# A two-layer hybrid trunk: norm roots moved from PSUM to SBUF, and the S5 table build moved inside the feed-forward loop

## The chip, the cores and the metric

One core of one Trainium2 chip runs the whole program in one launch. The metric is the device time of one execution in microseconds. The kernel before was run three times: 3224.44, 3228.87 and 3231.27 us, median 3228.87. One of these executions was profiled.

The core has TensorE (PE, with its weight loads as PEld), VectorE (DVE), ScalarE (ACT), GpSimd (POOL), and SyncE (SP), whose queue carries the weight stream. Each runs its own instructions in order, and they meet by semaphores.

## The reference, cut to what matters

```python
D_MODEL, SEQ, N_META, D_FF = 1024, 1024, 16, 2816     # 1040 tokens with the meta tokens

def rms_norm(x, w):
    xf = x.astype(jnp.float32)
    y = xf * lax.rsqrt(jnp.mean(xf * xf, axis=-1, keepdims=True) + EPS)
    return (y * w.astype(jnp.float32)).astype(x.dtype)

def swiglu_ffn(x, w_gate, w_up, w_down):
    return (jax.nn.silu(x @ w_gate) * (x @ w_up)) @ w_down

for i in range(DEPTH):                                # DEPTH = 2
    hn = rms_norm(h, norm_mix_pre[i])
    if i % 2 == 0:
        m = deltanet_stickbreak_mixer(hn, ...)        # layer 0
    else:
        m = s5_mixer(hn, ...)                         # layer 1
    h = h + rms_norm(m.astype(h.dtype), norm_mix_post[i])
    hn = rms_norm(h, norm_ffn_pre[i])
    f = swiglu_ffn(hn, ffn_w_gate[i], ffn_w_up[i], ffn_w_down[i])
    h = h + rms_norm(f, norm_ffn_post[i])
return h[:, N_META:]
```

The S5 mixer of layer 1 needs tables that depend on parameters alone: powers of the complex step, the input and output weights with them, and the short convolution kernel `k` between the steps of a block. The kernel builds them during the feed-forward part of layer 0.

## The kernel before, in words

**Layout.** Activations lie feature-major: 128 partitions by 8 tiles (KT) by 1040 tokens. Tokens are cut in three (CUTS: 352, 344, 344). Every weight slab (128 x 1024) is loaded by SP into `stage`, and GpSimd splits it into a high and a low part (L576, L580), so that a product is three matmuls: high by high, low by high, high by low (L604, L605, L606). Activations are split in the same way by ScalarE (high) and VectorE (low).

**Norms.** Between the big products stand norms r = 0 to 4; 0 is the first of the trunk, 1 stands behind the output projection w_out, 2 behind the feed-forward of layer 0, 3 behind the GLU, 4 is the last. For r = 1 to 3 each cut c has two roots: m = 0 is the norm of the branch (post) before it is added to the residual, m = 1 the norm of the residual (pre) for the next product. A root is a chain over engines. ScalarE squares 8 tiles in two halves (`norm_square`, L1135). TensorE sums them with a matrix of ones into bank 7 (`norm_sum`, L662). ScalarE takes the logarithm (L1143) and the exponential of minus one half of it (L1145), both in place in bank 7 (`norm_root`); each function needs its own table, loaded ahead of it. VectorE scales the 8 tiles with the root (`norm_post`, L1720, then the residual addition L1725; `norm_pre`, L1735). For m = 1 ScalarE then makes the high part (L1160) and VectorE the low part (`norm_low`, L1743), which counts up `x_ready`; the next product waits for that. Because bank 7 is read by VectorE, TensorE waits with the next sum for `nm_normed` or `nm_resid`. The order of all of it is written by hand in each engine's program, between the groups of the products.

**Feed-forward.** `ffn` runs 11 turns (PAIRS). In each, `hidden(i, c, f)` makes gate and up of half f of cut c, 48 matmuls; steps st = 2c + f on ScalarE and VectorE turn them into activations: silu (L1494), the product on VectorE (L2063), the high part (L1498), the low part (L2066). `down(i, c)` then adds to the accumulator through three banks, with VectorE's `add_down` (L2076).

**The table build.** In the layer-0 loop, eight turns also build one S5 tile each. VectorE runs `build_in` behind step 0, `build_out` behind step 1, `build_phases` behind step 2 and `build_k` (L2193) behind step 5. TensorE transposes the two halves of the input weights into bank 7 (`build_turn`, L673) behind hidden(i, 1, 0) and hidden(i, 1, 1), and ScalarE copies each out (`build_win`, L1512), which counts up `s5_win`. Each transpose waits for the copy before it, since there is one bank. `build_k` on TensorE (L681, L682) writes the same bank and waits for both copies:

```python
def build_turn(m, part):
    ...
    pe.wait_ge(s5["win"], 2 * m + part + 1)
...
def build_k(m):
    pe.wait_ge(s5["win"], 2 * m + 3)
```

Of the kernel before, what the change touches and what calls it, by code (L numbers as in the profile page):

```python
# [22 lines left out]
ACT = mybir.ActivationFunctionType  # L23

P = 128
N_META, SEQ, D = 16, 1024, 1024
T = N_META + SEQ
KT = D // P
# [7 lines left out]
CUTS = [(0, 352), (352, 344), (696, 344)]  # L36
HALF_CUTS = [(0, 176), (176, 176), (352, 172), (524, 172), (696, 172), (868, 172)]
CW = 352
# [127 lines left out]


def norm_views(carve, at):
    return {"h": [carve(at + KT * CW * i, KT, CW) for i in range(2)], "sq": carve(at + 2 * KT * CW, KT, CW)}


def conv_views(carve):
# [133 lines left out]
def trunk(nc, xT, wstream, small_in, const_in, s5_in, outT):  # L306
    with ExitStack() as ctx:
# [70 lines left out]
        nm_log = sem("nm_log")  # L378
        nm_root = sem("nm_root")
        nm_resid = sem("nm_resid")  # L380
        nm_normed = sem("nm_normed")
# [41 lines left out]
        nv = norm_views(carve, A1)  # L423
# [173 lines left out]
        def _(pe):  # L597
# [49 lines left out]
            def norm_sum(r, c, m):  # L647


                n = CUTS[c][1]  # L650
                e = norm_event(r, c, m)
                if r == 0 and c:
                    pe.wait_ge(nm_normed, c)
                elif r == 4 and c:
                    pe.wait_ge(nm_resid, 3 * (r - 1) + c)
                elif r and not m:
                    pe.wait_ge(nm_normed, 3 * r + c)
                for k in range(KT):
                    if k % 4 == 0:

                        pe.wait_ge(nm_square, 2 * e + k // 4 + 1)
                    last = mm(norm_sums[:, 0:n], ones, nv["sq"][:, k, 0:n], start=(k == 0), stop=(k == KT - 1))  # L662
                last.then_inc(nm_sum, 1)
# [3 lines left out]
            def build_turn(m, part):  # L667

                if part == 0:
                    pe.wait_ge(s5["m"], m + 1)  # L670
                pe.wait_ge(s5["win"], 2 * m + part + 1)
                for q in range(QP):
                    last = pe.transpose(bank[7][:, q * P:q * P + P], zb["m"][part][:, q, :], ident)  # L673
                last.then_inc(s5["win_t"], 1)
# [10 lines left out]
            def ffn(layer, r):  # L685
# [46 lines left out]
                with pe.Fori(1, end - 1) as i:  # L732
                    for c in range(3):
                        hidden(i, c, 0)
                        if layer == 0 and c == 1:
                            build_turn(i - 1, 0)
                        hidden(i, c, 1)
                        if layer == 0 and c == 1:
                            build_turn(i - 1, 1)
                    if layer == 0:  # L740
                        build_k(i - 1)
                    for c in range(3):
                        down(i, c)
                pair(end - 1)
# [356 lines left out]
        def _(act):  # L1101
# [35 lines left out]
            def norm_root(r, c, m):  # L1137

                n = CUTS[c][1]
                e = norm_event(r, c, m)  # L1140
                rs = norm_sums[:, 0:n]
                act.wait_ge(nm_sum, e + 1)
                A(rs, rs, ACT.Ln, scale=1.0 / D, bias=eps_col).then_inc(nm_log, 1)  # L1143
                act.wait_ge(nm_log, e + 1)
                A(rs, rs, ACT.Exp, scale=-0.5).then_inc(nm_root, 1)  # L1145

# [336 lines left out]
            def ffn(layer, r):  # L1483
# [50 lines left out]
                if layer == 0:  # L1534
# [5 lines left out]
                    with act.Fori(1, end - 1) as i:  # L1540
                        for st in range(6):
                            step(i, st)
                            if st in (2, 3):
                                build_win(i - 1, st - 2)
                        store_build(i - 1)
                        load_tab(i)
                    for st in range(3):
# [153 lines left out]
        def _(dve):  # L1701
# [7 lines left out]
            def norm_scale(r, c, m):  # L1709

                dve.wait_ge(nm_root, norm_event(r, c, m) + 1)
                return norm_sums[:, 0:CUTS[c][1]]

            def norm_post(r, c):

# [661 lines left out]
```

## Time and profile before

| | us |
|---|---|
| median of three runs | 3228.87 |
| the profiled execution, its own time | 3224.44 |
| its span, first to last instruction | 3222.7 |
| TensorE busy | 2870.7 (89%) |
| VectorE busy | 1250.6 (39%) |
| ScalarE busy | 698.0 (22%) |
| GpSimd busy | 948.5 (29%) |

Busy times don't add up to the span, since the engines work side by side. A busy TensorE is not one at its peak: a matmul of 344 columns shows 0.32 us, but the next starts 0.16 us later, so a stall is read from one start to the next. PEclk is the clock that TensorE was granted: 1.00 is 2.4 GHz, 0.50 is 1.2 GHz.

### The profile page before, as it was taken

To read this page: it belongs to the slowest core of one execution; us is meant where nothing else is said; L and a number is where in the kernel's file an instruction comes from. 1 tells how busy PE (TensorE), PEld (TensorE's weight loads), DVE (VectorE), ACT (ScalarE), POOL (GpSimd) and SP (SyncE) were. 2 spreads that over 40 slices of the span, in tenths; PEclk is the share of its full clock that TensorE was granted. 3 is DMA by queue.
4 is the path that set the end of the run, shared out by engine and by line. 5 is a ranking of instruction groups with operands and counts; after the bars stand their busy time and mean duration, and the time that the engine had idled before them with its cause. 6 is when DMAs were issued, how large, how long until landed. Compare 5 with 4: busy or idle time off the path is not lost.

```text
span 3222.7 us, 44723 instructions
## 1 busy us (share of the span) xinstructions
PE 2870.7 (89%) x17885; PEld 2733.7 (85%) x17885; DVE 1250.6 (39%) x2090; ACT 698.0 (22%) x1183; POOL 948.5 (29%) x390
## 2 busy tenths in 40 slices
PE   3999987875899999999999988457999999999996
PEld 2999976765678899999999978347989999999996
DVE  1665135553541444445543340361044222332234
ACT  3222134342543400000110142121052000000002
POOL 2343400000004344343334223102443334534330
PEclk8999989897999999999999989678999999999998
DMA  5122520001111222222213123793122111111102
GB/s 165 67 85 102 113 79 26 26 26 47 40 36 58 92 65 100 67 73 73 67 67 110 41 81 82 183 213 93 59 93 86 46 39 44 54 46 46 45 27 70
DMA packets 175487, 236.31 MB, mean 73 GB/s; under 512 B 56480, under 2 KB 140960, under 8 KB 173088
## 3 DMA queue, kind: packets, MB, share of 16 engines
q1 hardware_dynamic: 66064, 133.42, 14.0%
q10 hardware_dynamic: 109328, 101.54, 10.1%
q8 instruction: 70, 1.15, 0.1%
q14 instruction: 25, 0.20, 0.0%
HBM read 172.37 MB, written 62.55 MB: 73 GB/s over the span
## 4 chain that ended last, share of the span: by engine, by line
issue 34%; PE 30%; POOL 12%; DVE 9%; DMA 6%; ACT 4%; ACTq 2%; SPq 1%; POOLq 0%; DVEq 0%
POOL w_hi L576 8%; PE psum L604 5%; PE psum L605 5%; PE psum L606 5%; POOL w_lo L580 4%; DMA stage<-wstream 4%; PE psum L662 3%; DVE area L1796 2%; PE psum L848 2%; PE psum L981 2%; PE psum L840 1%; PE psum L953 1%; DVE area L1720 1%; DVE area L1725 1%; DMA area<-xT 1%
## 5 line engine op out<-in xcount | busy, mean ns | idle before, releaser
L604 PE MATMUL psum<-x_hi,w_hi 128*128 128x344 f32 (+2 forms) x3600 | 1165.1, 324 | 54.7 <-DVE x_lo L1743 26.9
L605 PE MATMUL psum<-x_lo,w_hi 128*128 128x344 f32 (+2 forms) x3600 | 1158.7, 322 | 0.0
L606 PE MATMUL psum<-x_hi,w_lo 128*128 128x344 f32 (+2 forms) x3600 | 1153.8, 320 | 0.0
L576 POOL TENSOR_TENSOR w_hi<-stage,const 128x1024 fp32r<-128x1024 f32 x193 | 470.0, 2435 | 2169.0 <-PE psum L606 2145.6
L604 PEld LDWEIGHTS psum<-x_hi,w_hi 128*128 128x128 f32 x3600 | 680.8, 189 | 62.7 <-DVE x_lo L1743 26.7
L605 PEld LDWEIGHTS psum<-x_lo,w_hi 128*128 128x128 f32 x3600 | 679.9, 189 | 1.9
L606 PEld LDWEIGHTS psum<-x_hi,w_lo 128*128 128x128 f32 x3600 | 681.0, 189 | 0.0
L580 POOL TENSOR_TENSOR w_lo<-stage,w_hi 128x1024 fp32r<-128x1024 f32 x193 | 482.6, 2500 | 15.1
L604 PE MATMUL psum<-act_hi,w_hi 128*128 128x344 f32 (+1 forms) x1056 | 347.3, 329 | 22.1 <-DVE area L2076 16.7
L606 PE MATMUL psum<-act_hi,w_lo 128*128 128x344 f32 (+1 forms) x1056 | 341.9, 324 | 0.0
L605 PE MATMUL psum<-act_lo,w_hi 128*128 128x344 f32 (+1 forms) x1056 | 341.0, 323 | 0.0
L1494 ACT ACTIVATE area<-psum 128x352 f32<-128x352 f32 (+1 forms) x132 | 60.7, 460 | 1227.9 <-PE psum L606 1227.8
L2063 DVE TENSOR_TENSOR area<-area,psum 128x352 f32<-128x352 f32 (+1 forms) x132 | 68.0, 515 | 659.9 <-ACT area L1494 659.9
L2076 DVE TENSOR_TENSOR area<-area,psum 128x344 f32<-128x344 f32 (+1 forms) x480 | 244.4, 514 | 193.3 <-PE psum L606 190.8
L604 PEld LDWEIGHTS psum<-act_hi,w_hi 128*128 128x128 f32 x1056 | 201.3, 191 | 28.0 <-DVE area L2076 21.4
L605 PEld LDWEIGHTS psum<-act_lo,w_hi 128*128 128x128 f32 x1056 | 203.1, 192 | 0.1
L606 PEld LDWEIGHTS psum<-act_hi,w_lo 128*128 128x128 f32 x1056 | 201.2, 191 | 0.0
L662 PE MATMUL psum<-area,const 128*128 128x344 f32 (+1 forms) x384 | 123.1, 476 | 63.2 <-ACT area L1135 54.1
L1804 DVE TENSOR_TENSOR area<-area 128x512 f32<-128x512 f32 (+6 forms) x298 | 159.0, 587 | 31.8 <-ACT area L1260 23.9
L662 PEld LDWEIGHTS psum<-area,const 128*128 128x128 f32 x384 | 75.2, 199 | 102.7 <-issue 57.3
L2066 DVE TENSOR_TENSOR act_lo<-area,act_hi 128x352 fp32r<-128x352 f32 (+1 forms) x132 | 101.9, 772 | 78.2 <-ACT act_hi L1498 78.2
L1735 DVE SCALAR_TENSOR_TENSOR area<-area,small,psum 128x344 f32<-128x344 f32 (+1 forms) x96 | 47.7, 570 | 129.8 <-ACT psum L1145 129.8
(212 smaller groups left out, 2400.0 us busy)
## 6 DMA issues: line engine op xcount, KB each, us to landing
stage<-wstream SPq DMA_DIRECT2D x193, 512.0 KB, 3.5
s_set<-area ACTq DMA_DIRECT2D x8, 1860.0 KB, 8.0
proj<-area ACTq DMA_DIRECT2D x28, 520.0 KB, 2.6
area<-proj ACTq DMA_DIRECT2D x40, 256.0 KB, 4.3
resid<-area ACTq DMA_DIRECT2D x6, 1376.0 KB, 6.1
area<-resid ACTq DMA_DIRECT2D x6, 1376.0 KB, 8.4
area<-proj ACTq DMA_DIRECT2D x12, 520.0 KB, 5.1
area<-xT ACTq DMA_DIRECT2D x4, 1376.0 KB, 8.7
```

What stands on the lines that cost most here:

```text
L576: pool.tensor_tensor(per_block(w_hi[:, slot, :]), per_block(stage[:, h, :]), all_ones, ALU.mult).then_inc(high_split, 1)
L580: pool.tensor_tensor(w_lo[:, slot, :], stage[:, h, :], w_hi[:, slot, :].bitcast(F32), ALU.subtract).then_inc(split_done, 1)
L604: mm(out[:, 0:n], w_hi[:, slot, wk], hi[:, xk, a:a + n], start=first, stop=False)
L605: mm(out[:, 0:n], w_hi[:, slot, wk], lo[:, xk, a:a + n], start=False, stop=False)
L606: return mm(out[:, 0:n], w_lo[:, slot, wk], hi[:, xk, a:a + n], start=False, stop=last)
L662: last = mm(norm_sums[:, 0:n], ones, nv["sq"][:, k, 0:n], start=(k == 0), stop=(k == KT - 1))
L848: last = mm(B[1][:, hs], v[s]["u"][:, hs], v[s]["t2"][:, hs], start=True, stop=True)
L981: last = mm(bank[6 + g % 2][:, 0:nq], sv["vt"][hd % 2][0:w, j * P:j * P + P], sv["wt"][g % 2][0:w, j, 0:nq], start=(j == 0), stop=(j == i))
L1804: tt = lambda o, a, b, op: ch(V.tensor_tensor(o, a, b, op))
L2063: V.tensor_tensor(f[st % 2][:, 0:n], gate[st % 2][:, 0:n], bank[2 * (st % 2) + 1][:, 0:n], mul).then_inc(act_f32, 1)
L2066: V.tensor_tensor(act_lo[:, st % 2, a:a + n], f[st % 2][:, 0:n], act_hi[:, st % 2, a:a + n].bitcast(F32), sub).then_inc(act_ready, 1)
L2076: last = V.tensor_copy(o, src) if first else V.tensor_tensor(o, o, src, add)
```

## The change

1. The logarithm now reads bank 7 and writes one of two new buffers in SBUF (`rs`, one for each m); the exponential works in place there, and VectorE reads the root from there.
2. TensorE's `norm_sum` waits for the logarithm of the root before (`nm_log`) instead of for VectorE. ScalarE's `norm_root` waits until VectorE has read that buffer's previous content (`nm_normed` or `nm_resid`).
3. In the layer-0 loop TensorE's `build_k` moves from behind hidden(i, 2, 1) to between hidden(i, 2, 0) and hidden(i, 2, 1).
4. ScalarE's two `build_win` copies move from behind steps 2 and 3 to behind steps 3 and 4.

```diff
 def norm_views(carve, at):
-    return {"h": [carve(at + KT * CW * i, KT, CW) for i in range(2)], "sq": carve(at + 2 * KT * CW, KT, CW)}
+    return {"h": [carve(at + KT * CW * i, KT, CW) for i in range(2)], "sq": carve(at + 2 * KT * CW, KT, CW),
+            "rs": [carve(at + 3 * KT * CW + CW * i, CW) for i in range(2)]}
...
                 n = CUTS[c][1]
                 e = norm_event(r, c, m)
-                if r == 0 and c:
-                    pe.wait_ge(nm_normed, c)
-                elif r == 4 and c:
-                    pe.wait_ge(nm_resid, 3 * (r - 1) + c)
-                elif r and not m:
-                    pe.wait_ge(nm_normed, 3 * r + c)
+                if e:
+                    pe.wait_ge(nm_log, e)
...
                         if layer == 0 and c == 1:
                             build_turn(i - 1, 0)
+                        if layer == 0 and c == 2:
+                            build_k(i - 1)
                         hidden(i, c, 1)
                         if layer == 0 and c == 1:
                             build_turn(i - 1, 1)
-                    if layer == 0:
-                        build_k(i - 1)
                     for c in range(3):
                         down(i, c)
...
-                rs = norm_sums[:, 0:n]
+                rs = nv["rs"][m][:, 0:n]
+                if m and 3 * r + c:
+                    act.wait_ge(nm_normed, 3 * r + c)
+                elif not m and 3 * (r - 1) + c:
+                    act.wait_ge(nm_resid, 3 * (r - 1) + c)
                 act.wait_ge(nm_sum, e + 1)
-                A(rs, rs, ACT.Ln, scale=1.0 / D, bias=eps_col).then_inc(nm_log, 1)
+                A(rs, norm_sums[:, 0:n], ACT.Ln, scale=1.0 / D, bias=eps_col).then_inc(nm_log, 1)
...
                             step(i, st)
-                            if st in (2, 3):
-                                build_win(i - 1, st - 2)
+                            if st in (3, 4):
+                                build_win(i - 1, st - 3)
...
                 dve.wait_ge(nm_root, norm_event(r, c, m) + 1)
-                return norm_sums[:, 0:CUTS[c][1]]
+                return nv["rs"][m][:, 0:CUTS[c][1]]
```

Below are the places where the order of instructions moves. ScalarE in the layer-0 loop, from the end of step 2 on, before; `area<-psum 128x344` is silu, `act_hi<-area` the high part, `area<-psum 128x512` the copy of bank 7:

```order
L1498 ACTIVATE act_hi<-area 128x344 [waits down_done]
L1509 ISA
L1511 ISA [waits s5_win_t]
L1512 ACTIVATE area<-psum 128x512 [waits s5_set_stored]
L1494 ACTIVATE area<-psum 128x344 [waits act_f32,gu_done]
L1495 REGISTER_ALU
L1498 ACTIVATE act_hi<-area 128x344 [waits down_done,act_f32]
L1509 REGISTER_ALU
L1512 ACTIVATE area<-psum 128x512 [waits s5_win_t]
```

And in the changed kernel, from the same step on (its lines are one further down):

```order
L1499 ACTIVATE act_hi<-area 128x344 [waits down_done]
L1495 ACTIVATE area<-psum 128x344 [waits act_f32,gu_done]
L1496 REGISTER_ALU
L1499 ACTIVATE act_hi<-area 128x344 [waits down_done,act_f32]
L1510 ISA
L1512 ISA [waits s5_win_t]
L1513 ACTIVATE area<-psum 128x512 [waits s5_set_stored]
L1495 ACTIVATE area<-psum 128x344 [waits act_f32,gu_done]
L1496 REGISTER_ALU
L1498 REGISTER_ALU [waits act_f32]
L1499 ACTIVATE act_hi<-area 128x344 [waits down_done]
L1510 REGISTER_ALU
```

The first copy of the bank now stands behind step 3, whose silu waits for gu_done; the second follows one step later in the same way.

TensorE in the changed kernel, behind the last matmul of hidden(i, 2, 0); `psum<-area 128x32` are the k products:

```order
L607 MATMUL psum<-x_hi,w_lo 128x344
L675 REGISTER_ALU
L678 MATMUL psum<-area 128x32 [waits s5_win]
L679 MATMUL psum<-area 128x32
...
L692 REGISTER_ALU [waits split_done]
L605 MATMUL psum<-x_hi,w_hi 128x344 [waits act_f32]
```

Before, the eight k products with their s5_win wait stood behind the last matmul of hidden(i, 2, 1), ahead of the first of `down`.

ScalarE at the root (1, 0, 1), before: the load of the logarithm's table, the logarithm, the load of the exponential's table, the exponential:

```order
L1455 ACTIVATE area<-psum 128x344 [waits group_done]
L1143 ACT_TABLE_LOAD
L1143 ACTIVATE psum<-psum,sb_eps 128x352 [waits nm_sum]
L1145 ACT_TABLE_LOAD
L1145 ACTIVATE psum<-psum 128x352 [waits nm_log]
```

And in the changed kernel:

```order
L1456 ACTIVATE area<-psum 128x344 [waits group_done]
L1144 ACT_TABLE_LOAD [waits nm_sum]
L1144 ACTIVATE area<-psum,sb_eps 128x352 [waits nm_normed]
L1146 ACT_TABLE_LOAD
L1146 ACTIVATE area<-area 128x352 [waits nm_log]
```

The wait for the sum has moved from the logarithm onto the table load ahead of it. It is so in 22 of the 24 roots; the two whose added wait would be for zero, (0, 0, 1) and (1, 0, 0), keep the old form.

## Rows read from the trace of the kernel before

**Rows 1.** The page: the engines' shares, TensorE's 40 slices and the granted clock.

```profile
PE 2870.7 (89%) x17885; PEld 2733.7 (85%) x17885; DVE 1250.6 (39%) x2090; ACT 698.0 (22%) x1183; POOL 948.5 (29%) x390
...
PE   3999987875899999999999988457999999999996
...
PEclk8999989897999999999999989678999999999998
```

**Rows 2.** Busy time by stretch: us, engines (instructions), PEclk, DMA share, GB/s.

```profile
1164.00:1235.30 71.30, 71.30 (x460) 71.26 (x459) 33.50 (x63) 6.93 (x15) 29.24 (x13) 1.00 0.23 77
```

**Rows 3.** Timeline of TensorE, layer-0 loop: start, us, engine, line, what.

```profile
1185.57 0.32 PE L606 MATMUL psum<-x_hi,w_lo 128*128 128x344 f32 x1
1185.73 0.60 PE L673 MATMUL psum<-const,area 128*128 128x128 f32 x4
...
1193.72 0.32 PE L604 MATMUL psum<-x_hi,w_hi 128*128 128x344 f32 x1
```

**Rows 4.** Timeline of ScalarE, same loop; in brackets idle time before and releaser.

```profile
1179.48 0.58 ACT L1512 ACTIVATE area<-psum 128x512 f32<-128x512 f32 x1
1185.93 0.46 ACT L1494 ACTIVATE area<-psum 128x344 f32<-128x344 f32 x1 [5.86 <-PE psum L606]
1186.96 0.49 ACT L1498 ACTIVATE act_hi<-area 128x344 fp32r<-128x344 f32 x1 [0.58 <-DVE area L2063]
1187.36 0.58 ACT L1512 ACTIVATE area<-psum 128x512 f32<-128x512 f32 x1
...
1195.04 0.49 ACT L1498 ACTIVATE act_hi<-area 128x344 fp32r<-128x344 f32 x1 [0.66 <-DVE area L2063]
```

**Rows 5.** Timelines: VectorE at the loop's build_k, TensorE at layer 1's down.

```profile
1204.09 0.28 DVE L2193 TENSOR_TENSOR area<-psum,area 128x128 f32<-128x128 f32 x1
1204.62 1.11 DVE L2076 TENSOR_TENSOR area<-area,psum 128x352 f32<-128x352 f32 x2 [0.25 <-DVE area L2193]
...
2466.43 0.43 PE L604 MATMUL psum<-act_hi,w_hi 128*128 128x352 f32 x1 [0.31 <-DVE area L2076]
```

**Rows 6.** TensorE's restarts after stalls, and the stretch behind two.

```profile
262.95 0.43 PE L604 MATMUL psum<-x_hi,w_hi 128*128 128x352 f32 x1 [2.60 <-ACT area L1246]
1818.20 0.43 PE L604 MATMUL psum<-act_hi,w_hi 128*128 128x352 f32 x1 [2.28 <-POOL w_lo L580]
1909.11 0.56 PE L662 MATMUL psum<-area,const 128*128 128x344 f32 x1 [2.58 <-DVE area L1735]
...
262.25:265.66 3.41, 2.71 (x17) 2.71 (x18) 3.31 (x5) 2.50 (x7) 2.92 (x2) 1.00 0.35 145
1818.72:1822.14 3.42, 3.42 (x14) 3.42 (x13) 0.96 (x2) 0.00 (x0) 0.00 (x0) 0.50 0.46 153
```

**Rows 7.** TensorE's restarts at sums and products behind norms.

```profile
46.34 0.94 PE L662 MATMUL psum<-area,const 128*128 128x344 f32 x1 [6.52 <-DVE area L1735]
1113.92 0.65 PE L604 MATMUL psum<-x_hi,w_hi 128*128 128x344 f32 x1 [4.43 <-DVE x_lo L1743]
```

**Rows 8.** Timeline of ScalarE at the root (3, 2, 1).

```profile
2431.26 1.28 ACT L1143 ACT_TABLE_LOAD   x1
2434.34 0.52 ACT L1143 ACTIVATE psum<-psum,sb_eps 128x344 f32<-128x344 f32 x1 [1.80 <-PE psum L662]
2434.88 1.28 ACT L1145 ACT_TABLE_LOAD   x1
2436.18 0.44 ACT L1145 ACTIVATE psum<-psum 128x344 f32<-128x344 f32 x1
```

**Rows 9.** VectorE's scaling with and without GpSimd beside it.

```profile
155.05 2.74 POOL L580 TENSOR_TENSOR w_lo<-stage,w_hi 128x1024 fp32r<-128x1024 f32 x1
155.67 6.11 DVE L1796 SCALAR_TENSOR_TENSOR area<-area,small 128x1040 f32<-128x1040 f32 x3
169.60 4.19 DVE L1796 SCALAR_TENSOR_TENSOR area<-area,small 128x1040 f32<-128x1040 f32 x3 [0.15 <-DVE area L1793]
1068.20 3.96 DVE L1735 SCALAR_TENSOR_TENSOR area<-area,small,psum 128x344 f32<-128x344 f32 x8 [8.68 <-ACT psum L1145]
```

## The prediction

> **What bounds the kernel now.** I read the page first: its span, the engines' shares, then the slices. TensorE is busy for 89% of the span, and the long stretches at 9 with a full clock are the two feed-forward stages [rows 1]. Next I took a stretch of about one iteration of the layer-0 feed-forward loop: 71.30 us, TensorE busy for all 71.30 at granted clock 1.00, VectorE for 33.50 and ScalarE for 6.93 [rows 2]. There is no slack on TensorE there, so a wait that the change gives it is paid in full, and whatever it takes off the other two is worth nothing. Outside the loops TensorE idles in a few places, and the last thing it waits for at each is the norm chain on ScalarE and VectorE [rows 7].
>
> **Part 1, the table build in the layer-0 loop (8 iterations).** Bank 7 holds one transposed half at a time: TensorE may write the second only when ScalarE has copied the first out (L1512), and may run the k products only when the second is copied out (s5_win). Before, the first copy follows step 2 and runs 1179.48 to 1180.06, while TensorE still has the whole group of step 3 to do; its second transpose starts at 1185.73, one pitch of 0.16 us after the last matmul, with no idle [rows 3, 4]. Now ScalarE does step 3 first. Step 3 starts only when that very group is complete (1185.93), and takes activation, VectorE product and the copy to act_hi until 1187.45; the bank copy behind it ends at 1187.94. That is the place where the second copy stands in rows 4, so its duration needs no guess. TensorE can restart at 1187.94 + 0.04 (the step between a releaser's end and the start of what waited, as from the matmul's end at 1185.89 to silu at 1185.93) = 1187.98 instead of 1185.73: 2.25 us lost. The same again one group later: the k products now stand between the two halves of step pair 2, and wait for the copy behind step 4. The act_hi copy of step 4 ends at 1195.53, the bank copy 0.49 later at 1196.02, restart 1196.06, where the next matmul now starts at 1193.72: 2.34 us. Behind the waiting matmul all of TensorE's queue stands. 8 x (2.25 + 2.34) = **36.7 us**. Bounds: 35 (if the restart is instant) to 41 (if a weight load of 0.2 us is exposed each time).
>
> The k products leave the place ahead of `down`, where their 1.7 us let VectorE catch up. The same place in layer 1, which has no builds, idles 0.31 us at 2466.43, about 0.17 over the pitch, waiting for VectorE's first addition. VectorE's build_k stays there and delays that addition by 0.53 us (1204.09 to 1204.62) [rows 5]. 0.17 + 0.53 = 0.70, times 8: **5.6 us** (bounds 0 and 8).
>
> **The clock.** Six stalls of 2.2 to 2.6 us in a dense stream stand in the trace. After four of them (restarts at 1818.20, 1852.54, 1882.33, 3132.96) the granted clock was 0.50, 1.2 GHz, for 3.41 us; after two (262.95, 1909.11) it stayed at 1.00 [rows 6]; three of the restarts and a stretch of either kind stand there. 3.41 us at half rate cost 1.7 us of work, and the 14 matmuls in that stretch instead of some 23 say the same. The 16 new stalls would read as 2.1 to 2.2 us of idle (1185.89 to 1187.98), a little shorter than those that fell, so I take half of them: 8 x 1.7 = **13.7 us**. Bounds: none and all, 0 to 27.
>
> **Part 2, the norm roots.** What it can win is that TensorE's next sum waits for the logarithm alone, not for VectorE's reading of bank 7. That wait ends a TensorE stall at only two places: 46.34 (the squares are ready 2.9 us earlier) and 1909.11 [rows 6, 7]. Elsewhere the squares or x_ready come last, so removing it is worth nothing: the work that sets the time is the chain sum, logarithm, exponential, scaling, residual, squares.
>
> Against it stands the table load. Before, the load of the logarithm's table carries no wait and runs while the sum is being made: 2431.26 to 2432.54, then 1.80 us idle until the sum ends [rows 8]. The added wait pushes the nm_sum wait onto the table load in 22 of 24 roots (the order of instructions on ScalarE shows it), so 1.28 us now come behind the sum, in the chain. By place:
> - Start: 2.9 us earlier by the squares, two loads in the chain: -0.3.
> - After w_out_b: one load ahead of the squares of cut 1 delays the second sum little (0.35), one in the root of (1,1,0), one in the last root before x_ready at 1113.92, with the port contention below: 6.5.
> - End of layer 0 into ssm_in: two loads by the start of hidden(end)'s last sums (2.6), 1.2 more at (2,1,1), 2.4 taken back where the sum at 1909.11 now starts with its squares, so 2.6 to x_ready 8, and one more load to x_ready 9: 3.9.
> - glu_b into layer 1: 1.5 from the first two, 1.3 from the third, 1.3 from the last, the rest contention: 7.5.
> - The end, where nothing overlaps: three loads, 3.8.
>
> **Contention.** VectorE's scaling now reads two tensors from SBUF instead of one and PSUM. With a PSUM operand, eight of them at 1068.20 took 3.96 us although GpSimd was busy throughout. The same instruction kind on two SBUF tensors (L1796): three took 4.19 us alone and 6.11 us with about 2.1 us of a GpSimd split beside them [rows 9]. Four groups of eight run beside GpSimd: the one at 1068.20, the one ahead of it, and their two counterparts behind glu_b. If all of the overlap is paid they get 2 to 5 us longer each; of that I put 2.5 us in the w_out stage and 3 us in the glu stage on the path, since sums already queued on TensorE cover the rest. Part 2 in sum: -0.3 + 6.5 + 3.9 + 7.5 + 3.8 = **21.4 us**. Bounds: 8 (one load per stage, no contention) and 34 (all of it).
>
> The Trainium skill (SBUF — State Buffer, "Who interferes with whom") says that a VectorE instruction with two SBUF inputs and a GpSimd instruction that reads SBUF exclude each other for a whole instruction, the second one blocking. The trace agrees in that about 2.1 us of overlap cost 1.9 us [rows 9]; by that rule the contention would be at the upper end.
>
> The Trainium skill (ScalarE: Activation LUTs, "What ACT_TABLE_LOAD costs") puts a switch at 1283 ns for the load and about 1380 ns more for a drain. The load agrees, the drain doesn't show: the load at 2434.88 is followed by its activation 1.30 us later [rows 8]. By that rule each load moved into the chain would cost 2.66 us, and part 2 would be some 15 us more.
>
> **Sum.** 36.7 + 5.6 + 13.7 + 21.4 = 77.4 us. On the profiled execution (3224.44 around its span of 3222.7) that gives 3301.8. It is the lowest of the three runs; the median is 4.4 above it, so I predict 3306.
>
> **Rivals.**
> - *The clock holds.* The stalls are shorter than every one that fell, and two longer ones did not. Then 63.7 us over the median: 3293. Chance 0.12.
> - *The chain forgives the table loads.* ScalarE might come late to most sums anyway, with its table load behind the sum already, so that only the loop pays: 36.7 + 5.6 + 13.7 = 56 us, 3285. Against it: ScalarE idled 1.80 us before the logarithm in rows 8. Chance 0.07.
> - *Everything is paid.* All 16 stalls drop the clock and the norm term is at its upper end: 41 + 8 + 27 + 34 = 110, 3339. Chance 0.12.
> - *Faster.* The early release of bank 7 is what counts: the waits at 46.34 and 1909.11 shrink by 2.9 and 2.4 us, and TensorE never meets the ScalarE copies in the loop, because a group of 7.95 us is longer than step and copy together. Then 3229 - 5 = 3224. It would need the copy done before the group's end; but step 3 waits for exactly that end (1185.93), and the rival decides for itself only if a loop stall is below 0.3 us. Chance 0.02.
> - *Nothing changes.* The s5_win waits are met as before and the loads cancel the releases: 3229. Chance 0.02.
>
> The forecast itself has 0.65. Leaving out the far end of the heavy case and the last two, the range is 3278 to 3336. A difference below 0.2% (6.5 us) can't be told from none here. Faster 0.02, same 0.02, slower 0.96.
>
> **What would show it.** In the changed profile: TensorE idle ahead of the transposes and of the k products, 16 times some 2.1 us, released by ScalarE's bank copy; that copy behind steps 3 and 4; an iteration of the layer-0 loop of some 78 us instead of 71; slices with clock under 1.00 in the layer-0 loop; logarithm table loads that start after the last L662 matmul, not before; VectorE's scaling over 0.57 us beside GpSimd; and the layer-1 loop unchanged. No idle at the transposes would refute part 1, and idle there without lower clock would put the time near 3293.

## The result and the profile after

| | median (us) | runs | profiled execution, its span |
|---|---|---|---|
| before | 3227.18 | 4, from 3224.44 to 3231.27 | 3224.44, 3222.7 |
| changed | 3341.19 | 4, from 3330.31 to 3347.69 | 3347.99, 3346.2 |

The profiled execution of the changed kernel is a fifth one, the longest. The ratio is 1.0349, with a 95% interval of 1.0319 to 1.0379: the changed kernel is slower by 114 us. I had predicted 3306 and a range of 3278 to 3336. The direction is right, the size is not, and the range does not hold the time.

First the page of the changed kernel, against [rows 1]. Its first row gives each engine's busy time, share and instructions, the next two TensorE's busy share and granted clock in 40 slices, in tenths; the last is the group of VectorE's scalings behind a root, with busy time and mean nanoseconds.

```profile
PE 2918.0 (87%) x17885; PEld 2772.3 (83%) x17885; DVE 1273.1 (38%) x2090; ACT 699.9 (21%) x1183; POOL 944.9 (28%) x390
...
PE   3999987776998999999999987547988999999996
...
PEclk8999988985999999999999998678999999999998
...
L1721 DVE SCALAR_TENSOR_TENSOR area<-area,small 128x344 f32<-128x344 f32 (+1 forms) x96 | 73.6, 839 | 124.9 <-ACT area L1146 124.9
```

The same 17885 matmuls are 47 us longer busy, so part of the loss is clock; the rest of the 123.5 us of span is idle time. A scaling of this group takes 839 ns in the mean; one with nothing in its way takes some 570.

Next the span of the changed kernel cut at the same matmuls as that of the kernel before. Each row is a stretch: its length, each engine's busy time (instructions), the granted clock, DMA. From the top: up to the delta-net, delta-net, stick-breaking, w_out and what leads into layer 0, the layer-0 loop from its first to its last transpose, its end up to the S5 products, S5, and glu with layer 1 and the end.

```profile
0.00:426.64 426.64, 363.67 (x2217) 355.32 (x2217) 162.94 (x239) 100.28 (x153) 154.38 (x66) 0.95 0.35 107
426.64:831.47 404.83, 307.35 (x1907) 266.57 (x1908) 194.19 (x396) 141.15 (x314) 0.00 (x0) 0.82 0.12 34
831.47:965.18 133.71, 126.45 (x785) 97.61 (x785) 78.55 (x109) 78.00 (x181) 0.00 (x0) 0.96 0.07 25
965.18:1207.69 242.51, 217.25 (x1250) 203.75 (x1250) 92.11 (x114) 66.99 (x83) 90.49 (x36) 0.96 0.23 76
1207.69:1768.38 560.69, 521.88 (x3250) 515.48 (x3248) 240.82 (x454) 49.22 (x103) 201.77 (x84) 0.98 0.20 67
1768.38:2135.97 367.59, 306.34 (x1796) 293.13 (x1794) 102.94 (x157) 80.50 (x94) 117.88 (x48) 0.92 0.32 88
2135.97:2274.99 139.02, 78.72 (x640) 66.66 (x640) 87.91 (x118) 27.83 (x27) 0.00 (x0) 0.71 0.81 183
2274.99:3346.20 1071.21, 996.36 (x6052) 973.76 (x6050) 313.63 (x503) 155.88 (x228) 380.39 (x156) 0.97 0.17 55
```

The kernel before, cut in the same way, gives 428.83, 389.39, 133.89, 225.67, 505.91, 359.80, 138.65 and 1040.56; these are its rows for the fourth, the fifth and the last stretch:

```profile
952.11:1177.78 225.67, 215.47 (x1251) 203.22 (x1251) 77.02 (x114) 66.56 (x83) 91.42 (x36) 0.98 0.24 82
1177.78:1683.69 505.91, 505.91 (x3249) 505.65 (x3248) 240.46 (x452) 48.45 (x102) 203.18 (x84) 1.00 0.22 75
2182.14:3222.70 1040.56, 988.90 (x6054) 969.08 (x6050) 296.45 (x503) 155.36 (x228) 381.60 (x156) 0.98 0.17 57
```

The differences are -2.2, +15.4, -0.2, **+16.8**, **+54.8**, **+7.8**, +0.4 and **+30.7**. The four in bold are stages in which the forecast had a loss. The fifth stretch ends at the last transpose, so the rest of the eighth iteration counts in the sixth. The second difference, 15.4 us, lies in a stage that no edit touches.

Inside the layer-0 loop, TensorE's restarts in one iteration, of the changed kernel. The number in brackets is the idle time ahead, with its releaser.

```profile
1217.90 0.55 PE L670 MATMUL psum<-const,area 128*128 128x128 f32 x3 [2.10 <-ACT area L1513]
1228.32 0.41 PE L678 MATMUL psum<-area 128*128 128x32 f32 x2 [2.18 <-ACT area L1513]
1243.38 0.43 PE L605 MATMUL psum<-act_hi,w_hi 128*128 128x352 f32 x1 [0.98 <-DVE area L2077]
```

The windows of one iteration, and of the stretch at half clock in it:

```profile
1215.80:1294.46 78.66, 73.40 (x457) 72.53 (x456) 33.43 (x63) 6.69 (x14) 28.84 (x12) 0.98 0.21 69
1230.59:1234.00 3.41, 3.41 (x14) 3.41 (x13) 0.00 (x0) 0.00 (x0) 3.33 (x3) 0.50 0.42 145
```

All three stalls stand where the forecast put them, and in [rows 2] there was none. The clock falls to half once in each of the eight iterations, after the second stall, for 3.41 us.

At the head of layer 0 stands the thing that I had far too small. The rows are VectorE's, ScalarE's, GpSimd's and TensorE's of the changed kernel, in this order.

```profile
1066.53 16.66 DVE L1721 SCALAR_TENSOR_TENSOR area<-area,small 128x344 f32<-128x344 f32 x8 [4.93 <-ACT area L1146]
1083.22 3.02 DVE L1726 TENSOR_TENSOR area<-area 128x2752 f32<-128x2752 f32 x1
...
1062.85 1.28 ACT L1144 ACT_TABLE_LOAD   x1 [0.15 <-PE psum L659]
1064.15 0.55 ACT L1144 ACTIVATE area<-psum,sb_eps 128x344 f32<-128x344 f32 x1
...
1069.45 2.54 POOL L581 TENSOR_TENSOR w_lo<-stage,w_hi 128x1024 fp32r<-128x1024 f32 x1
1071.96 2.65 POOL L577 TENSOR_TENSOR w_hi<-stage,const 128x1024 fp32r<-128x1024 f32 x1
...
1087.78 6.28 PE L659 MATMUL psum<-area,const 128*128 128x344 f32 x16 [13.68 <-ACT area L1132]
```

Eight scalings take 16.66 us: six of them 2.65 to 2.72 us each, the length of the GpSimd instruction beside them, and two 0.57. They keep the squares, and with them the next sum, from TensorE for 13.68 us. The table load starts at the sum's end and no longer runs beside it.

And the same eight scalings of the kernel before, which read the root from PSUM, with GpSimd's instructions beside them, and TensorE's wait for the same sum:

```profile
1051.14 3.96 DVE L1720 SCALAR_TENSOR_TENSOR area<-area,small,psum 128x344 f32<-128x344 f32 x8 [5.25 <-ACT psum L1145]
...
1050.52 2.40 POOL L580 TENSOR_TENSOR w_lo<-stage,w_hi 128x1024 fp32r<-128x1024 f32 x1
1054.23 2.40 POOL L576 TENSOR_TENSOR w_hi<-stage,const 128x1024 fp32r<-128x1024 f32 x1 [1.31 <-DMA stage<-wstream]
...
1060.96 0.85 PE L662 MATMUL psum<-area,const 128*128 128x344 f32 x2 [0.83 <-ACT area L1135]
```

GpSimd pauses for 1.31 us beside these. Beside the next eight, at 1068.20 in [rows 9], it doesn't, and they take 3.96 us as well.

### The profile page after: what moved, and what is told of

Read it like the earlier page. It is cut to its first block, busy times and chain, and to the rows that moved or that the text cites. A ratio compares the mean times of both kernels' runs of the same rounds, so it can differ in the third digit from the quotient of the medians.

```text
span 3346.2 us, 44754 instructions
## 1 busy us (share of the span) xinstructions
PE 2918.0 (87%) x17885; PEld 2772.3 (83%) x17885; DVE 1273.1 (38%) x2090; ACT 699.9 (21%) x1183; POOL 944.9 (28%) x390
## 4 chain that ended last, share of the span: by engine, by line
PE 34%; issue 34%; POOL 11%; DVE 7%; DMA 6%; ACT 4%; ACTq 2%; SPq 1%; POOLq 0%; DVEq 0%
POOL w_hi L577 7%; PE psum L605 7%; PE psum L606 6%; PE psum L607 6%; POOL w_lo L581 4%; DMA stage<-wstream 4%; PE psum L659 3%; PE psum L845 2%; DVE area L1721 2%; PE psum L978 1%; PE psum L837 1%; PE psum L950 1%; DVE area L1726 1%; DVE area L1736 1%; PE psum L853 1%
## 5 line engine op out<-in xcount | busy, mean ns | idle before, releaser
L605 PEld LDWEIGHTS psum<-x_hi,w_hi 128*128 128x128 f32 x3600 | 688.8, 191 | 62.6 <-DVE x_lo L1744 32.7
L606 PEld LDWEIGHTS psum<-x_lo,w_hi 128*128 128x128 f32 x3600 | 687.6, 191 | 1.9
L607 PEld LDWEIGHTS psum<-x_hi,w_lo 128*128 128x128 f32 x3600 | 688.4, 191 | 0.0
L581 POOL TENSOR_TENSOR w_lo<-stage,w_hi 128x1024 fp32r<-128x1024 f32 x193 | 473.0, 2451 | 15.1
L1721 DVE SCALAR_TENSOR_TENSOR area<-area,small 128x344 f32<-128x344 f32 (+1 forms) x96 | 73.6, 839 | 124.9 <-ACT area L1146 124.9
```

The lines of the kernel that those rows point to most:

```text
L581: pool.tensor_tensor(w_lo[:, slot, :], stage[:, h, :], w_hi[:, slot, :].bitcast(F32), ALU.subtract).then_inc(split_done, 1)
L605: mm(out[:, 0:n], w_hi[:, slot, wk], hi[:, xk, a:a + n], start=first, stop=False)
L606: mm(out[:, 0:n], w_hi[:, slot, wk], lo[:, xk, a:a + n], start=False, stop=False)
L607: return mm(out[:, 0:n], w_lo[:, slot, wk], hi[:, xk, a:a + n], start=False, stop=last)
L1721: last = V.scalar_tensor_tensor(out=acc[:, k, a:a + n], in0=acc[:, k, a:a + n], scalar=small[:, at:at + 1], in1=rr, op0=mul, op1=mul)
```

## The experiments

Theory A in them: the loop costs its stalls and its clock; the norms cost mostly the scalings beside GpSimd, and the table load's new place some more; the delta-net stage's 15 us are not the change's.

### 1. The loop moves undone

```diff
 (from the changed kernel)
-                        if layer == 0 and c == 2:
-                            build_k(i - 1)
+                    if layer == 0:
+                        build_k(i - 1)
...
-                            if st in (3, 4):
-                                build_win(i - 1, st - 3)
+                            if st in (2, 3):
+                                build_win(i - 1, st - 2)
```

> The changed kernel with both moves in the ffn loop undone; only the norm edits are left. Theory A (the loop costs what its trace shows: eight iterations by 78.6 instead of 71.1 us = 60 us, the rest of the 114 us lies in the norms and in the delta-net stage's clock): 3341 - 60 = 3281 us, between 3266 and 3284 according to whether the delta-net stage again spends some 50 us more at half clock. Rival B (the norms' excess is a follow-up of the loop's stalls, through the clock): 3255 or less, which is the 3250 that the prediction's own terms give for the norms alone.

Measured: 3280.77 us (3272.17 to 3285.24, 4 runs), ratio to the kernel before 1.0153, from 1.0118 to 1.0188. Theory A. Of the loop nothing is left (505.91 us from first to last transpose), and the stall ahead of the sum stands at 13.67 us, where the changed kernel had 13.68: the norms' loss doesn't come from the loop's. The trace also parts the sixth stretch: it takes 363.86 us here and 364.00 with the loop moves alone (the second experiment), against 359.80, so of its 7.8 us some 4 belong to each.

### 2. The loop moves alone

The same two places, changed in the kernel before, and nothing else.

> The kernel before with the two moves in the ffn loop and nothing else. Theory A: 3227 + 60 = 3287 us, with an iteration of 78.6 us and one drop of the clock in each, and the norms as before. Rival B (the loop's cost depends on where the norms before it leave the clock and the stream): under 3275 or over 3300. If the delta-net stage's 15.6 us are a matter of how the whole program falls on the clock and not of the edits, they may show here too.

Measured: 3289.26 us (3283.04 to 3294.88, 4 runs), ratio 1.0184, from 1.0150 to 1.0218. An iteration takes 78.62 us and the clock falls eight times:

```profile
1257.00:1335.62 78.62, 73.38 (x459) 72.49 (x457) 33.41 (x63) 6.70 (x14) 28.82 (x12) 0.98 0.20 69
```

The two halves add up: 1.53% and 1.84% are 3.4%, against 3.5% for the whole change, each of them good to 0.3 or 0.4 points. There is no large effect that only both together have.

### 3. The wait for the sum taken off the table load

```diff
 (from the changed kernel, norm_root on ScalarE)
+                act.wait_ge(nm_sum, e + 1)
                 if m and 3 * r + c:
                     act.wait_ge(nm_normed, 3 * r + c)
                 elif not m and 3 * (r - 1) + c:
                     act.wait_ge(nm_resid, 3 * (r - 1) + c)
-                act.wait_ge(nm_sum, e + 1)
```

In the changed kernel as in this one the wait written last is carried by the table load, the other by the activation behind it. In the changed kernel the load waited for the sum; here the load waits for VectorE, which is met early, and only the activation for the sum.

> The changed kernel with one line moved: in the norms ScalarE waits for the column sum last, behind the wait for VectorE, so that its table load (which carries the first wait) no longer starts at the end of the sum. Theory A (what the norms lost is VectorE's scalings beside GpSimd, and the table load's 1.3 us count only where the sum is waited for): 2 to 6 us are won, 3335 to 3339. Rival C (the later table load is the larger part of the 38 us that the w_out stage and glu lost): 3305 to 3325.

Measured: 3321.62 us (3312.68 to 3328.36, 4 runs), ratio 1.0281, from 1.0244 to 1.0318. That is 20 us won, not the 2 to 6 of theory A. Rival C's range is met in its upper part, though C named it the larger part of the norms' loss, and the fourth and seventh experiments give the scalings more. ScalarE in this kernel:

```profile
1051.33 1.28 ACT L1144 ACT_TABLE_LOAD   x1
1053.15 0.55 ACT L1144 ACTIVATE area<-psum,sb_eps 128x344 f32<-128x344 f32 x1 [0.53 <-PE psum L659]
```

The load is over before the sum ends. The stalls at norms shrink by the load each: the one ahead of layer 1 from 5.87 us (restart 2563.45) to 4.55, one ahead of glu's last sum from 2.45 to 1.10, those in the end from 2.53 and 8.46 to 1.18 and 7.12. They are some ten places of 1.3 us, and the clock stands at half for less long behind them, in the last stage for 61.4 us in place of 74.5. In the stages: 242.5 to 239.8, 367.6 to 361.6 and 1071.2 to 1058.1 us. I had counted only the places where a sum was last, and not the clock.

### 4. The scalings read SBUF, nothing else

```diff
 (from the kernel before; the buffers `rs` are added as in the change)
-                A(rs, rs, ACT.Exp, scale=-0.5).then_inc(nm_root, 1)
+                A(nv["rs"][m][:, 0:n], rs, ACT.Exp, scale=-0.5).then_inc(nm_root, 1)
...
-                return norm_sums[:, 0:CUTS[c][1]]
+                return nv["rs"][m][:, 0:CUTS[c][1]]
```

> The kernel before with one edit: Exp writes the reciprocal root to SBUF and VectorE's scalings read it from there instead of from PSUM; all waits, and the release of the bank, are the old ones. Theory A (with both inputs in SBUF each scaling is held up by a whole instruction of GpSimd's split): eight scalings at the head of the two ffn stages take about 16.7 us instead of 4.0, so 2 x 12.7 = 25 us or a little more, 3250 to 3258. Rival D (the 16.7 us come from where the changed waits put the scalings): 3225 to 3232. Rival C (table loads and waits) gives the same as D here.

Measured: 3253.32 us (3246.79 to 3264.33, 6 runs), ratio 1.0069, from 1.0047 to 1.0092. Theory A. With every wait in its old place the scalings and the stall are back:

```profile
1057.05 16.07 DVE L1721 SCALAR_TENSOR_TENSOR area<-area,small 128x344 f32<-128x344 f32 x8 [5.27 <-ACT area L1146]
...
1079.64 2.09 PE L663 MATMUL psum<-area,const 128*128 128x344 f32 x3 [13.62 <-ACT area L1136]
```

The only trace is of the slowest of the six executions (3264.33 us). In it the fourth stretch is 14.2 us longer than in the kernel before, the sixth 2.7 and the last 19.1, 36 us in all, where the medians say 24.

### 5 and 6. Each half of the loop change alone

Five has only ScalarE's copies one step later in the kernel before, six only TensorE's k products between the last two hidden groups.

> The kernel before with one half of the loop change: ScalarE's two window copies come one step later, TensorE's k products stay behind the last hidden group. Theory A (a stall costs its length and what the clock adds): the transposes of the second part still find their copy late, 2.1 us in each of eight iterations, the k products no longer do; 17 us, and up to 8 x 1.7 us more if the clock falls at each: 3244 to 3258. Rival E (one stall of 2 us in an iteration is absorbed by the queue of matmuls, only both together cost): 3225 to 3235.

> The kernel before with the other half of the loop change: the k products between the last two hidden groups, the copies at their old step. Theory A: the copies are long there, no stall; only the wait at the first down matmul grows from 0.33 to 0.96 us, 8 x 0.63 = 5 us: 3229 to 3235. With the half above, the sum is to fall short of the 62 us of both moves together by what the second stall and its clock cost: 8 x (2.2 + 0 to 1.7) us. Rival E: no change here, 3225 to 3229.

Measured: 3261.27 us (3251.25 to 3267.07, 6 runs), ratio 1.0098, from 1.0071 to 1.0125, and 3239.41 us (3231.89 to 3251.57, 10 runs), ratio 1.0036, from 1.0018 to 1.0053. Both cost something, so rival E falls for both. Both lie above the range of theory A, the first by 3 us and the second by 4, and why is not shown: in the traces the loop is 24.7 and 11.5 us longer, where the medians are 33 and 11. The four fences are the timeline of TensorE at a restart and the windows of an iteration, first of five, then of six:

```profile
1265.15 0.66 PE L673 MATMUL psum<-const,area 128*128 128x128 f32 x4 [2.10 <-ACT area L1512]
```

```profile
1263.05:1337.99 74.94, 72.84 (x456) 72.54 (x456) 33.49 (x63) 6.70 (x14) 28.99 (x12) 0.98 0.21 72
```

```profile
1204.78 0.43 PE L604 MATMUL psum<-act_hi,w_hi 128*128 128x352 f32 x1 [1.39 <-DVE area L2076]
```

```profile
1247.74:1320.42 72.68, 71.30 (x459) 70.97 (x457) 33.87 (x63) 6.69 (x14) 28.87 (x12) 1.00 0.22 74
```

A late copy alone makes one stall of 2.10 us, and in this trace the clock fell after four of the eight: 74.94 us is an iteration in which it does. Moved k products make the first `down` matmul wait 1.39 us, where I had expected 0.96: TensorE has 1.7 us less to do while VectorE's additions are as far away as before. An iteration is 1.6 us longer. The two halves give 1.34% and both together 1.84%; what the sum lacks is the stall of the k products on the second copy, 2.18 us in eight iterations (0.54%), which needs both moves. These sums are good to some 0.3%.

### 7. GpSimd held back at the scalings

```diff
 (from the changed kernel, GpSimd's weight split)
+                    if before is None and name in ("ffn0", "ffn1"):
+                        if j == 1:
+                            pool.wait_ge(nm_resid, 2 if name == "ffn0" else 8)
+                        if j == 3:
+                            pool.wait_ge(nm_normed, 5 if name == "ffn0" else 11)
```

> The changed kernel with GpSimd held back at the head of the two ffn stages: its second split waits until the normalised columns' eight scalings are done, its fourth until those of the next part are. Theory A (SBUF to SBUF scalings beside GpSimd's split): the eight L1721 scalings take 4.0 to 4.6 us again and not 16.7, the stall of 13.7 us falls to about 1, and the clock doesn't fall there: 25 to 35 us are won, 3306 to 3316. Rival D (the scalings are slow for another reason): no gain, and the split is late: 3341 or more. Rival F (the scalings are quick, but the weights that GpSimd splits come late and TensorE waits for them instead): 3325 to 3341, with L605 waiting for POOL behind the norm.

Measured: 3308.61 us (3300.53 to 3320.34, 4 runs), ratio 1.0248, from 1.0202 to 1.0294: 33 us less than the changed kernel, by two added waits in each of the two stages. Theory A. VectorE, GpSimd and TensorE:

```profile
1052.04 3.99 DVE L1727 SCALAR_TENSOR_TENSOR area<-area,small 128x344 f32<-128x344 f32 x8 [4.93 <-ACT area L1152]
1056.07 3.02 DVE L1732 TENSOR_TENSOR area<-area 128x2752 f32<-128x2752 f32 x1
...
1059.26 2.35 POOL L583 TENSOR_TENSOR w_hi<-stage,const 128x1024 fp32r<-128x1024 f32 x1 [15.10 <-DVE area L1732]
...
1060.62 0.82 PE L665 MATMUL psum<-area,const 128*128 128x344 f32 x2 [1.01 <-ACT area L1138]
```

The same instructions on the same operands take 3.99 us without GpSimd beside them. GpSimd idles 15.10 us, and TensorE doesn't miss the weights: between 1045 and 1200 us nothing that it waits for is GpSimd's. The stall ahead of the sum is 1.01 us and the clock stays up there.

The fourth stretch takes 232.65 us in place of 242.51, the last 1052.25 in place of 1071.21. In the last the clock stands at half for 52.1 us in place of 74.5, which is why the gain there is larger than the 12.7 us of its stall. In the fourth it is smaller, because the GpSimd work that was held back now runs beside the third group of eight scalings, and TensorE waits behind it. In the changed kernel that group had no GpSimd instruction beside it and took 4.00 us (at 1116.36):

```profile
1085.43 8.84 DVE L1727 SCALAR_TENSOR_TENSOR area<-area,small 128x344 f32<-128x344 f32 x8 [3.98 <-ACT area L1152]
...
1099.67 0.53 PE L665 MATMUL psum<-area,const 128*128 128x344 f32 x1 [2.73 <-ACT area L1138]
```

The same new stall stands in the last stretch (2.76 us). So the waits move a part of the collision and take away the rest.

### 8. One table for both functions

```diff
 (from the kernel before, at the head of norm_root)
+                nc.scalar.preload_act_table_set("natural_log_exp_and_others")
```

> The kernel before with one table for both of ScalarE's functions in the norm's root (a set that holds ln and exp is loaded ahead of the wait for the sum), so that the two table loads of 1.28 us between the column sum and Exp go: Theory A (each stall at a norm, 4.43 us twice, 2.28, 1.08, 7.01, 2.08 and the first ones, holds two table loads): 1.3 to 2.6 us in each of some eight places, 3207 to 3219. Rival G (the stalls end on VectorE's scalings and splits and not on ScalarE): 3224 to 3229.

Measured: 3207.50 us (3197.64 to 3219.82, 10 runs), ratio 0.9935, from 0.9914 to 0.9956. Faster than the kernel before. ScalarE at the root that [rows 8] show, and TensorE's restart ahead of layer 0, which was at 1113.92 in [rows 7]:

```profile
2427.80 1.28 ACT L1139 ACT_TABLE_LOAD   x1
2430.89 0.52 ACT L1144 ACTIVATE psum<-psum,sb_eps 128x344 f32<-128x344 f32 x1 [1.80 <-PE psum L662]
2431.44 0.44 ACT L1146 ACTIVATE psum<-psum 128x344 f32<-128x344 f32 x1
...
1117.87 0.49 PE L604 MATMUL psum<-x_hi,w_hi 128*128 128x344 f32 x1 [3.16 <-DVE x_lo L1744]
```

No load stands between logarithm and exponential: 2430.89 to 2431.44 where it was 2434.34 to 2436.18. The stall goes from 4.43 to 3.16 us, by 1.27, one load; the largest one in the end goes from 7.01 to 5.73. So these two functions don't each need a table of their own, as I wrote of the kernel before; each had one there.

### 9 and 10. The norm edits mended, and with one table

Nine is the changed kernel with the loop undone, the wait order of three and the hold of seven. Ten adds the line of eight.

> The norm edits alone (both loop moves undone) with two mends: ScalarE waits for the column sum last, and GpSimd is held back while the scalings at the head of the two ffn stages run. Theory A (the norms' 54 us are the table load's place, 20 us in the third experiment, and GpSimd beside the scalings, 33 us in the seventh): 3281 - 20 - 33 = 3228 us, 3220 to 3236, so the same as before; the earlier release of the sums' bank gives nothing by itself. Rival H (the two overlap, since both lie in the same stalls): 3240 to 3250. Rival I (the early release gains once it is not paid for): under 3217.

> As the ninth, with one table for ln and exp in the norm's root. Theory A: the one table takes what it took from the kernel before, 21 us, off the ninth's time, if that is 3228: 3202 to 3214, no better than the kernel before with one table (3207.5). Rival I: under 3200, a version better than both. Rival J (the tables' gain and the mended order are the same 1.3 us, counted twice): 3215 to 3228.

Measured: nine 3232.36 us (3223.07 to 3236.88, 10 runs), ratio 1.0001, from 0.9984 to 1.0018. Theory A: within the 6 us of the interval, the scalings and the table load's place are all that the norm edits cost, and the early release is worth no time that this measurement finds. It does release early (TensorE's second start is at 43.82 us in place of 46.34 in [rows 7]), but the next stall, 16.44 us before and 16.18 us now, waits for squares.

The traces show that this zero is a sum. The fourth stretch takes 228.93 us against 225.67 in the kernel before, and the last is longer by the same 3.3 us: here too GpSimd, held back, runs beside the third group of scalings, and the sum behind it waits for 2.05 us where the kernel before has no such stall.

```profile
1087.81 9.50 DVE L1727 SCALAR_TENSOR_TENSOR area<-area,small 128x344 f32<-128x344 f32 x8 [3.30 <-ACT area L1152]
...
1102.72 0.72 PE L665 MATMUL psum<-area,const 128*128 128x344 f32 x1 [2.05 <-ACT area L1138]
```

The first stretch, in which the early release works, takes 426.5 us in the mean of the seven profiles that have the release, from 423.2 to 433.4, and 430.0 in the seven others, from 425.7 to 433.3. Whether it wins some 3 us there stays open.

Ten: 3198.59 us (3196.21 to 3213.31, 5 runs), ratio 0.9915, from 0.9888 to 0.9943, below theory A's range by a little, where rival I has it. It is the fastest of all and beats both kernels, but its interval overlaps with that of eight, from another comparison; whether the early release adds anything to one table stays open.

### 11 and 12. Both kernels once more

> The changed kernel once more, for a second profile of it. What is asked is the delta-net stage, whose code no edit touches: 389 us of the kernel before and 405 us of the changed one, by how long its clock stood at half. Theory K (the clock's course there differs from execution to execution): another length, 386 to 400 us, with 85 to 135 us at half clock, and the rest of the stages as in the first profile within 1 us. Rival L (the edits bring it about, by where the stage starts): 404 to 406 us again.

> The kernel before once more, for the same question: by theory K its delta-net stage takes some other length than 389.4 us with 95.6 us at half clock, within 385 to 400 us; by rival L the same within 1 us.

Measured: 3327.08 and 3227.79 us, one execution each. The delta-net stage of the changed kernel's second execution, then of the second one of the kernel before:

```profile
424.11:809.71 385.60, 286.20 (x1908) 248.05 (x1908) 193.89 (x396) 141.26 (x314) 0.00 (x0) 0.88 0.12 36
```

```profile
433.32:826.80 393.48, 294.62 (x1907) 255.31 (x1908) 194.09 (x396) 141.27 (x314) 0.00 (x0) 0.85 0.12 35
```

The same code took 404.83 and 385.60 us in two executions of one kernel, 389.39 and 393.48 in two of the other. Over the 14 profiles here it lies between 385.6 and 404.8, longer where the mean clock is lower. VectorE and ScalarE are as busy in all. Theory K, though its own ranges for the stage (from 386) and for the rest (1 us) were a little narrow: 15 us of the first comparison of traces were not the change's. The stages from w_out to the S5 products repeat within 0.3 us and the last one within 1 us; stick-breaking, S5 and the start differ by up to 2.2, 3.4 and 4.5 us.

## Why the prediction was wrong, point by point

Leaving the delta-net stage out of all four profiles, the changed kernel takes 2941 and 2940 us and the kernel before 2833 and 2833: 106 to 109 us are the change's by the traces. The medians say 114, the two halves apart 109. The forecast had 77.4. Its norm term is what failed, and in it the price of the contention.

- **The stalls in the loop: right.** They stand in the places and with the releasers forecast. 2.10 and 2.18 us is their idle time, which the forecast had as 2.1 to 2.2. From one matmul's start to the next they lose 2.25 and 2.34 us, the very numbers of the forecast: 36.7 us in eight iterations.
- **The cushion at `down`: right in place, small.** 0.98 us of idle time is 1.14 from start to start beyond the pitch of 0.16; I had 0.70. Of the difference 0.30 is a misreading of [rows 5]: the 0.31 us there is idle time already, so the loss is 0.31 + 0.16 = 0.47 and not 0.17. What makes the remaining 0.14 was not looked into.
- **The clock in the loop: the number right, in part by luck.** The clock fell after half of the 16 stalls, always after the second of an iteration, in both profiles of the changed kernel. That it would be the second, the forecast didn't say; it took half of them because they were a little shorter than the stalls behind which it fell in the kernel before. In the trace of experiment three, with the same loop, the clock stood at half for ten times 3.41 us, once after both stalls and twice after the first alone, and the loop took 564.1 us against 560.7. After the single stall of 2.10 us in experiment five it fell in four of eight cases. In all the loop came to 8 x (78.66 - 71.08) = 60.6 us against 56.0, and most of the 4.6 is the cushion.
- **The table load behind the sum: right in mechanism, somewhat small.** Of 21.4 us for the norms, all but the 5.5 of contention, 15.9, were for this. Taking the load out of the chain again won 20 us. The sixth stretch, where there is no contention to speak of in the forecast, had 3.9 us and got 4.1 with the loop undone; in it the load's removal takes 6.0 us off, and the scalings alone add 2.7. The stalls it lengthened also held the clock down longer, and I had given the norm part no clock at all: it went into the loop's term only. In the windows the stage ahead of layer 0 has a clock of 0.96 where it had 0.98.
- **The contention: the step that failed.** I put 2.5 and 3 us on the path, 5.5 in all. The runs show 3253.32 - 3229.31 = some 24 us for this edit alone (ratio 1.0047 to 1.0092: 15 to 30 us; 36 in its trace), and 33 us won when GpSimd is held back. So the size is known only roughly, but it is three to six times the forecast's. "2 to 5 us longer each" came from three scalings of 1040 columns beside one GpSimd instruction [rows 9], where the loss was about the overlap. That doesn't carry over to short scalings beside a GpSimd that never pauses: six of the eight last as long as a whole split instruction, 2.65 us and more, and the eight need 16.66 us, 12.7 more. "Sums already queued on TensorE cover the rest" was wrong with it: TensorE had nothing left for 13.7 us. For two of the four groups the forecast did hold. The ones behind the second root (L1736, at 1097.82) took 8.29 us, 4.3 more than with PSUM, and cost nothing: with the scalings alone changed, TensorE's restart behind them waits for 4.48 us, where it was 4.43. The rule of the Trainium skill (SBUF — State Buffer, "Who interferes with whom"), an exclusive lock between the two engines when both of VectorE's inputs lie in SBUF, agrees with the 16.66 and 3.99 us, and so do the 3.96 us of [rows 9] with a PSUM operand beside a busy GpSimd. I had cited it and then priced the term near its lower end.
- **The drain: not there.** The Trainium skill (ScalarE: Activation LUTs, "What ACT_TABLE_LOAD costs") has 2.66 us for a switch, the drain included. One load less took 1.27 us off the stall in experiment eight, and the load's new place added 1.32 us to the one ahead of layer 1 (4.55 to 5.87). The traces have the load alone.
- **The upper bound of 34 us for the norms** didn't hold either: 49 us were measured with the loop undone (0.0153 of 3229, with 38 to 61 for the interval). The rival "everything is paid", 3339, comes nearest the time, but by another path: its loop is at 76 us, where 61 were measured, and its norms at 34.
- **The layer-1 loop** is unchanged within 1 us, as said (687.5 us from the restart ahead of it to the first one behind it, 686.7 before), and the end cost 5.5 us against 3.8.

## What to carry to other kernels

Before a VectorE operand is moved from PSUM to SBUF, look what GpSimd does in that stretch: with both inputs in SBUF a short instruction can last as long as the GpSimd instruction beside it, so count instructions and not overlap. Holding GpSimd back helps only as far as its work doesn't meet the next such group. Of two waits ahead of an activation that needs another table, one lands on the table load (in both forms tried here the one written last): see that it is the one met early, or take one table that holds both functions. And before a difference between two traces is explained, take a second trace of one kernel: a stage with no edit in it moved here by 19 us.

## What the runs showed of the hardware that I had not expected

- A VectorE instruction of 0.57 us with two SBUF operands beside a GpSimd that doesn't pause took 2.65 us or more in six cases of eight. Two engines that are 38% and 28% busy in the mean cost some 25 us in this way.
- Holding GpSimd back for 15.10 us made TensorE wait for no weights in that stage, but the work held back made a later group of scalings last 8.84 us in place of 4.00.
- A stall of 2.10 us sometimes lets the clock fall and sometimes not, in one and the same loop (four of eight in experiment five); with a second stall of 2.18 us some 10 us behind it, it fell after the second, and only there, in every iteration of four profiles, and in a fifth (experiment three) once after both and twice after the first alone.
- The mean clock of the delta-net stage was between 0.82 and 0.88 in four profiles of the same code, and its length went with it.
